# Folded norm sums, a need-first order on two engines, vectors loaded first and last outputs stored per tile, in a two-layer streaming encoder

## The diff under test

- `arrange` gives each operation a `need`: the record number of the earliest matmul that depends on it, directly or through others. On VectorE and ScalarE the ready operation with the smallest need goes first; the other engines keep the record order.
- A NormJob with `fold` adds the upper 64 partitions of the sum of squares to the lower 64 and the reverse (two ScalarE copies across the halves, one GpSimd add), puts the high part on partitions 0 to 63 and the remainder on 64 to 127, and sums with one matmul instead of two. Of the 34 jobs that go through these matmuls 30 are folded; the third mixer group of layer 0 and the first three of layer 1 are not.
- The DMA of layer 0's vectors (`pv`) is issued before the first loads of the input.
- In the last FFN group of layer 1 each output tile is stored by its own DMA, alternating between the queues of SyncE and ScalarE, instead of one DMA for two tiles.

```diff
--- before.py
+++ after.py
@@ -31,7 +31,7 @@
 class _Op:
     __slots__ = ("eng", "fn", "reads", "writes", "kind", "stream", "is_output", "eidx", "sidx",
                  "waits", "signal", "sig", "K", "epoch", "gidx", "chain", "alias",
-                 "preds", "after", "succ", "left", "cost", "table", "size", "shared", "start", "end", "span", "half", "then")
+                 "preds", "after", "succ", "left", "cost", "table", "size", "shared", "start", "end", "span", "half", "then", "need")
 
 
 class _Probe:
@@ -231,6 +231,8 @@
                 p.succ.append(op)
             for p in op.after:
                 p.then.append(op)
+        for op in reversed(self.ops):
+            op.need = op.gidx if op.eng == "pe" else min((q.need for q in op.succ), default=len(self.ops))
         free = {e: 0.0 for e in self.ENGS}
         pend = {e: [] for e in self.ENGS}
         table, halves = None, False
@@ -247,7 +249,7 @@
                     t = max(t, p.end + (TO_PE if op.eng == "pe" else TO_OTHER))
             for p in op.after:
                 t = max(t, p.start + p.cost)
-            pend[op.eng].append((t, op.gidx, op))
+            pend[op.eng].append((t, op.need if op.eng in ('dve', 'act') else op.gidx, op.gidx, op))
 
         def done(ops):
             for q in ops:
@@ -290,9 +292,9 @@
                 continue
             e = self.ENGS[e]
             half = e == "pe" and halves
-            pick = min((x for x in pend[e] if x[0] <= t), key=lambda x: (half and not x[2].half, x[1]))
+            pick = min((x for x in pend[e] if x[0] <= t), key=lambda x: (half and not x[3].half, x[1], x[2]))
             pend[e].remove(pick)
-            op = pick[2]
+            op = pick[3]
             if op.table is not None and op.table != table:
                 t += TABLE
                 table = op.table
@@ -763,8 +765,9 @@
         class NormJob:
 
 
-            def __init__(self, src, src_res, segs, dst, dres, l, ni, zero=None, lead0=0, keep=None):
+            def __init__(self, src, src_res, segs, dst, dres, l, ni, zero=None, lead0=0, keep=None, fold=True):
                 self.keep = keep
+                self.fold = fold
                 self.src, self.src_res, self.segs, self.dst, self.dres = src, src_res, segs, dst, dres
                 self.l, self.ni, self.zero, self.lead0 = l, ni, zero, lead0
                 self.A = min(s[0] for s in segs)
@@ -809,8 +812,16 @@
                 if self.keep is not None:
                     return
                 A, B = self.A, self.B
-                copy("pool", nhl[:, 0, A:B], sqx[0][:, A:B], ["sqx0"], ["nh"])
-                tt("pool", nhl[:, 1, A:B], sqx[0][:, A:B], nhl[:, 0, A:B], ALU.subtract, ["sqx0", "nh"], ["nl"])
+                if not self.fold:
+                    copy("pool", nhl[:, 0, A:B], sqx[0][:, A:B], ["sqx0"], ["nh"])
+                    tt("pool", nhl[:, 1, A:B], sqx[0][:, A:B], nhl[:, 0, A:B], ALU.subtract, ["sqx0", "nh"], ["nl"])
+                    return
+                for h in range(2):
+                    act(sqx[1][64 - h * 64:128 - h * 64, A:B], sqx[0][h * 64:64 + h * 64, A:B], ACTF.Copy, ["sqx0"], ["sqx1"])
+                tt("pool", sqx[0][:, A:B], sqx[0][:, A:B], sqx[1][:, A:B], ALU.add, ["sqx0", "sqx1"], ["sqx0"])
+                copy("pool", nhl[:, 1, A:B], sqx[0][:, A:B], ["sqx0"], ["nl"])
+                tt("pool", nhl[:, 0, A:B], sqx[0][:, A:B], nhl[:, 1, A:B], ALU.subtract, ["sqx0", "nl"], ["nh"])
+                act(nhl[0:64, 0, A:B], nhl[0:64, 1, A:B], ACTF.Copy, ["nl"], ["nh"])
 
             def root(self):
                 A, B = self.A, self.B
@@ -818,8 +829,9 @@
                     bk = self.bk
                 else:
                     bk = PB.get()
-                    mm(psb[:, bk, A:B], ones[:, :], nhl[:, 0, A:B], True, False, ["nh", "ones"], pr(bk))
-                    mm(psb[:, bk, A:B], ones[:, :], nhl[:, 1, A:B], False, True, ["nl", "ones"], pr(bk))
+                    mm(psb[:, bk, A:B], ones[:, :], nhl[:, 0, A:B], True, self.fold, ["nh", "ones"], pr(bk))
+                    if not self.fold:
+                        mm(psb[:, bk, A:B], ones[:, :], nhl[:, 1, A:B], False, True, ["nl", "ones"], pr(bk))
                 self.bk = bk
                 act(psb[:, bk, A:B], psb[:, bk, A:B], ACTF.Ln, pr(bk) + ["epst"], pr(bk), bias=epst[:, 0:1], scale=1.0)
                 act(psb[:, bk, A:B], psb[:, bk, A:B], ACTF.Exp, pr(bk), pr(bk), scale=-0.5)
@@ -1434,7 +1446,12 @@
                             stt(xs[i][:, hh, a:b], psb[:, bks[c], a:b], s, xs[i][:, hh, a:b], ALU.mult, ALU.add,
                                 pr(bks[c]) + [f"xs{i}", "hvt"], [f"xs{i}"])
                     PB.put(bks[c])
-                    if hh == 1:
+                    last = l == 1 and g is fg[1][-1]
+                    if last:
+                        for (a, b, t) in g.osegs:
+                            dma(out[2 * p + hh, :, t - HALO:t - HALO + b - a], xs[i][:, hh, a:b], [f"xs{i}"], [], f"xs{i}", True,
+                                eng="act" if hh else "sp")
+                    elif hh == 1:
                         d = None
                         for (a, b, t) in g.osegs:
                             to = t if l == 0 else t - HALO
@@ -1451,9 +1468,9 @@
         mg = [mixer_groups(l) for l in range(2)]
         fg = [ffn_groups(l) for l in range(2)]
 
-        def mix_norm(l, G, keep=None):
+        def mix_norm(l, G, keep=None, fold=True):
             src, sr = (xT, res_none) if l == 0 else (x1, res_of("x1"))
-            return NormJob(src, sr, G.nsegs, G.X[0], G.X[1], l, 0, lead0=G.lead0, keep=keep)
+            return NormJob(src, sr, G.nsegs, G.X[0], G.X[1], l, 0, lead0=G.lead0, keep=keep, fold=fold)
 
         def fold_pool(l, g):
             br = wv("brp", 4)
@@ -1498,12 +1515,12 @@
                      reads=[wraw[l][1], f"pv{l}"], writes=[f"wpt{l}"])
 
         G0, G1, G2 = mg[0][0:3]
-        nj2 = mix_norm(0, G2)
+        nj2 = mix_norm(0, G2, fold=False)
         ast["eng"] = "dve"
+        dma(pv[:, 0:PVL], pvec[:, 0:PVL], [], ["pv0"], "c0", eng="sp")
         nj0.load(0, eng="sp")
         nj0.load(2, eng="sp")
         dma(hvt[:], hv_d, [], ["hvt"], "c1", eng="sp")
-        dma(pv[:, 0:PVL], pvec[:, 0:PVL], [], ["pv0"], "c0", eng="sp")
         nj1.load(0, eng="sp")
         nj1.load(2, eng="sp")
         dma(invc[:], invc_d, [], ["invc"], "c4", eng="sp")
@@ -1683,7 +1700,7 @@
                 if i + 1 < NFG:
                     job = ffn_norm(l, fs[i + 1])
                 elif l == 0:
-                    first, job = mix_norm(1, mg[1][0]), mix_norm(1, mg[1][1])
+                    first, job = mix_norm(1, mg[1][0], fold=False), mix_norm(1, mg[1][1], fold=False)
                 else:
                     job = None
 
@@ -1721,7 +1738,7 @@
                     if job is not None:
                         job.root()
                         job.scales()
-                ffn_down(l, g, before, mix_norm(1, mg[1][2]) if end else None, begin_1() if end else ())
+                ffn_down(l, g, before, mix_norm(1, mg[1][2], fold=False) if end else None, begin_1() if end else ())
         assert not castq
         S.emit()
     return nc
```

## What the kernel has to compute

```python
def rms_norm(x, g):
    y = xf * lax.rsqrt(jnp.mean(xf * xf, axis=-1, keepdims=True) + EPS)
    return (y * g).astype(x.dtype)

def trunk_layer(x, ...):
    xn = rms_norm(x, norm_mix)
    q, k, v, pin, gates = split(xn @ w_in)
    a = sliding_window_attention(rms_norm(q), rms_norm(k), v, sinks)
    pl = pool_mixer(pin)                      # trailing means, w_pool, pool_scale
    g = sigmoid(gates + gate_bias)
    x = x + (g[0] * (a @ w_br_attn) + g[1] * (pl @ w_br_pool)) @ w_out
    h = causal_depthwise_conv3(rms_norm(x, norm_ffn) @ w_up)
    x = x + (gelu(h_gate) * h_value) @ w_down
```

## The kernel as it stood

| | before |
|---|---|
| time, median of 3 runs | 3297.81 us (3297.19 to 3302.41) |
| the profiled execution, its own time | 3297.83 us |
| its span on the slowest core (all cores) | 3296.2 us (3286.7 to 3296.2) |
| TensorE busy with matmuls | 3242.6 us, 98% |
| VectorE, ScalarE, GpSimd busy | 2133.8, 1569.0, 1009.3 us |
| mean DMA rate | 97 GB/s |
| granted TensorE clock, mean of the cores | 0.995 to 0.998 of full speed |
| chain that ended last | PE 93%, DMA 3%, DVE 2%, issue 1%, ACT 1% |

### Profiler output for the unedited kernel

How to read it: one execution, slowest core, us unless ns; L and a number is a source line. 1 busy time by engine, 2 the same in 40 slices (tenths; PEclk the granted TensorE clock), 3 DMA queues, 4 the chain that set the end, 5 groups by cost and what they waited for, 6 DMA issues and landing times.

```text
span 3296.2 us, 53679 instructions; the slowest of 8 cores (3286.7 to 3296.2 us)
## 1 busy us (share of the span) xinstructions
PE 3242.6 (98%) x17682; PEld 1597.9 (48%) x17835; DVE 2133.8 (65%) x3379; ACT 1569.0 (48%) x2557; POOL 1009.3 (31%) x1151
## 2 busy tenths in 40 slices
PE   6999999999999999999999999999999999999999
PEld 3544444444444444444444444444455555555554
DVE  4656655657766776677656565665568666686665
ACT  4544444425544554446545444443346544465443
POOL 4232222115432343224342222221233332233211
PEclk9999999999999999999999999999999999999999
DMA  9565554555332334223426222222641122111211
GB/s 199 105 128 116 116 116 103 117 190 172 86 103 83 73 75 111 85 68 68 155 81 158 79 77 77 77 77 105 212 137 49 50 69 69 41 52 47 69 47 46
DMA packets 147617, 320.44 MB, mean 97 GB/s; under 512 B 26352, under 2 KB 85520, under 8 KB 140624
## 3 DMA queue, kind: packets, MB, share of 16 engines
q1 hardware_dynamic: 132896, 211.67, 20.6%
q0 software_dynamic: 6592, 56.79, 11.3%
q10 hardware_dynamic: 7856, 48.53, 4.3%
HBM read 304.18 MB, written 115.41 MB: 127 GB/s over the span
## 4 chain that ended last, share of the span: by engine, by line
PE 93%; DMA 3%; DVE 2%; issue 1%; ACT 1%; SPq 0%; POOL 0%; ACTq 0%; DVEq 0%; POOLq 0%
PE psb L674 91%; PE psb L680 2%; DMA xsl<-xT 1%; DMA sph<-sph 1%; DVE xn L692 1%; DMA xsl<-x 0%; PE psb L1189 0%; DVE tg L692 0%; ACT psb L686 0%; DVE PT L689 0%; SPq L699 0%; DMA atok<-wpt 0%; ACT L686 0%; POOL win L689 0%; DVE xsl L692 0%
## 5 line engine op out<-in xcount | busy, mean ns | idle before, releaser
L674 PE MATMUL psb<-xn,w_up 128*128 128x482 bf16 (+3 forms) x6336 | 1259.2, 362 | 0.0
L674 PEld LDWEIGHTS psb<-xn,w_up 128*128 128x128 bf16 x6336 | 620.0, 98 | 635.9
L689 POOL TENSOR_TENSOR actT<-ug,uv 128x480 bf16<-128x480 f32 (+3 forms) x360 | 424.8, 1180 | 1101.8 <-ACT ug L686 959.9
L692 DVE SCALAR_TENSOR_TENSOR ug<-psb,pv,ug 128x480 f32<-128x480 f32 (+3 forms) x792 | 557.6, 704 | 122.2 <-ACT ug L686 43.5
L674 PE MATMUL psb<-actT,w_dn 128*128 128x480 bf16 (+3 forms) x3168 | 634.5, 361 | 0.1
L692 DVE SCALAR_TENSOR_TENSOR uv<-psb,pv,uv 128x480 f32<-128x480 f32 (+3 forms) x792 | 556.9, 703 | 64.7 <-ACT uv L686 15.0
L686 ACT ACTIVATE ug<-psb,pv 128x480 f32<-128x480 f32 (+3 forms) x396 | 291.0, 735 | 543.3 <-PE psb L674 532.9
L674 PE MATMUL psb<-xn,w_eg 128*128 128x512 bf16 x1985 | 459.9, 379 | 4.2 <-DVE tg L692 2.1
L674 PEld LDWEIGHTS psb<-actT,w_dn 128*128 128x128 bf16 x3168 | 309.3, 98 | 313.6
L686 ACT ACTIVATE uv<-psb,pv 128x480 f32<-128x480 f32 (+3 forms) x396 | 292.1, 738 | 187.0 <-PE psb L674 186.5
L686 ACT ACTIVATE tg<-psb,hgb 128x512 f32<-128x512 f32 (+2 forms) x288 | 185.4, 649 | 326.8 <-PE psb L674 312.3
(11 more groups left out here) (169 smaller groups left out, 2554.3 us busy)
## 6 DMA issues: line engine op xcount, KB each, us to landing
wb<-wun POOLq DMA_DIRECT2D x42, 1024.0 KB, 10.6
xsl<-x SPq DMA_DIRECT2D x68, 512.0 KB, 6.1
xm<-xsl SPq DMA_DIRECT2D x64, 512.0 KB, 5.2
xsl<-xT SPq DMA_DIRECT2D x58, 512.0 KB, 6.4
w_up<-wb ACTq DMA_DIRECT2D x22, 1024.0 KB, 6.5
xsl<-xm SPq DMA_DIRECT2D x28, 482.0 KB, 7.4
xsl<-xm SPq DMA_DIRECT2D x28, 480.0 KB, 5.1
x<-xsl SPq DMA_DIRECT2D x28, 480.0 KB, 3.7
```

What stands on the lines that cost most here:

```text
L674: S.op("pe", lambda e: e.matmul(out=out, lhsT=lhsT, rhs=rhs, start=start, stop=stop), reads=reads, writes=writes)
L689: S.op(eng, lambda e: e.tensor_tensor(out=out, in0=a, in1=b, op=op), reads=reads, writes=writes)
L692: S.op("dve", lambda e: e.scalar_tensor_tensor(out=out, in0=a, scalar=s, in1=b, op0=op0, op1=op1), reads=reads, writes=writes)
```

## A guess before measuring

TensorE was taken to bound the kernel, busy for 3242.6 of 3296.2 us. The terms 6.3 + 0.7 + 3, with 0 for the vectors, made 10 us won: 3288 us, range 3280 to 3297.

## Timing with the edit

Run time stayed within half a per cent, down by 0.3%.

The changed kernel took 3289.72 us (median of 8 runs, lowest 3288.35), the kernel before, on the same chip, 3303.9 us (lowest 3297.19). Some of these runs were disturbed on one die; the ratio of the undisturbed ones is 0.997, with a 95% interval of 0.996 to 0.9979, and that is the figure to go by: 0.3%, about 9.9 us. The profiled execution took 3288.52 us, with spans of 3277.0 to 3287.0 us on its cores.

What follows compares the result with a forecast made beforehand.

Steps and rivals of the forecast that it cites:

- the fold: In 30 norm jobs, one matmul fewer each on TensorE's path: 3.6 us for FFN plus 2.7 us for mixer, 6.3 us.
- the smaller last stores: At the kernel's end, a one-tile store carries half the bytes of a two-tile store: an estimated 0.7 us less.
- the order: Need-first scheduling wins back part of TensorE's 53.6 idle us, in the head and at the change of layers: 3 us.
- the vectors: In the head, loading them first spares one short wait and delays the first input by about as much: 0.
- a removed matmul is worth its busy time over its count: In TensorE's full pipeline, a matmul adds 0.20 us at FFN width and 0.22 us at 512 columns.
- The longer chain: Norm jobs' added ScalarE copies and GpSimd add count nothing: engines half idle, sum ready several microseconds before its matmul.
- the rival: Copies and add (2.9 us) come late or FFN drains starve: 15 us cost at 30 jobs, 3306 us; slower 0.11.
- The 53.6 us: TensorE's idle time in the 3296.2 us span: 25.8 in the first 80, the rest short waits between stages.

## Review

### Why the prediction was right

The forecast was 3288 us, with 10 us won: 6.3 by the fold, 0.7 by the smaller last stores, 3 by the order, nothing by the vectors. Measured were 3289.72 us and a ratio of 0.997 (0.996 to 0.9979), 9.9 us. That interval goes from 6.9 to 13.2 us, so the agreement of the sums doesn't by itself confirm the parts.

**The main cause is the fold: 30 matmuls fewer on an engine that has hardly a gap.** With the fold put alone into the kernel before, the ratio was 0.9981 (0.9971 to 0.9991), 6.3 us; with all but the fold it was 0.9992 (0.9982 to 1.0002), 2.6 us. TensorE's idle time on a core with every matmul record is 39.1 of 3292.4 us before, and none of it lies in the FFN stages. On that core the matmuls of the norm sums fell from 68 with 19.6 us busy to 38 with 13.3 us, which is 0.21 us for each one removed. Eight folded jobs lie in each FFN stage (from its first to its last up-projection), and with the fold, alone or with the rest, these stages were 1.5 to 1.6 us shorter (930.4 to 928.8 or 928.9, 889.1 to 887.5), 0.2 us each; without it they were 930.5 and 889.1. The step "a removed matmul is worth its busy time over its count (0.20 to 0.22 us), not its mean duration (0.36 to 0.38 us)" was the right one; by mean durations the forecast would have been 11 us for the fold.

The Trainium skill, TensorE: Matmul & The Clock Gate, "Step-by-step: what each phase is for", says that a stream of matmuls is spaced by the columns streamed, since one's drain overlaps the next one's fill, and gives 216 ns for 512 columns. The trace agrees to about 2%: 225.9 us over 1024 matmuls of `w_out` is 221 ns.

**The longer chain costs nothing, as forecast.** The prediction counted nothing for it, since the sum would be ready several microseconds before its matmul; the rival was that two copies, an add and a copy more would come late. With the whole change ScalarE's last copy of each job (into `nhl`, the tile with high part and remainder) took about 0.6 us, as this group of core 5 shows (count: min/median/max ns, first to last start):

```profile
L688 ACT ACTIVATE nhl<-nhl x30: 580/600/617, 171.5 to 3106.6; 64x512 bf16<-64x512 bf16 x12, 64x482 bf16<-64x482 bf16 x8, 64x460 bf16<-64x460 bf16 x8, 64x468 bf16<-64x468 bf16 x1
```

The copy that comes closest to its matmul on that core is the first (start us, us, operation):

```profile
171.47 0.62 ACT L688 ACTIVATE nhl<-nhl 64x512 bf16<-64x512 bf16 x1
184.55 0.38 PE L676 MATMUL psb<-nhl,ones_s 128*128 128x512 bf16 x1
```

It ends 12.5 us ahead; the other 29 end 16 to 45 us ahead, and on core 1 it is the same. TensorE's waits of core 5 (releaser: us in total, times, longest) begin as follows, and none of the thirteen entries is a wait on the norm sum:

```profile
PE psb L676 <- DVE sqx L691: 9.7, 1, 9.7
PE psb L676 <- DVE xn L694: 6.5, 4, 3.6
PE psb L682 <- ACT srt L688: 4.4, 2, 3.3
```

The first is a wait for the squares of the first input, which TensorE sums; the others lie nearly all in the head and at the change of layers. Two other cores have one wait of 0.9 us on `nhl`, in the head, where the job isn't folded; core 1 of the kernel before has such a wait of 1.0 us. And ScalarE (48% to 49%) and GpSimd (31% to 32%) took the work into their idle time.

**The end: 0.7 us forecast, 0.9 measured.** From the last up-projection to the end, 37.9 us became 37.0 on the median core, and 36.8 to 37.2 against 37.7 to 38.0 on all of them. The gain comes from the stores: this stage took 36.9 to 37.2 us (medians) in all four kernels that store per tile, whatever else they have, and 37.9 to 38.2 in the four that don't; a last store of 225 KB landed in about 2.0 us, one of 450 KB in 2.8.

**The order: 3 us forecast, 2.6 us measured alone (ratio 0.9992, 0.998 to 1.0004), but not in the place that was named.** The prediction had the order win back idle time, in the head and at the change of layers. What shows on most cores is the mixer of layer 0, which that step didn't name: with the order alone it went from 594.45 to 593.3 us, and in the changed kernel it takes 591.8 us where it takes 592.9 with only the order of before put back. On the change of layers the order shows nothing clear (704.5 before, 704.65 with the order alone). And TensorE's idle time didn't fall: on a core with every record it was 39.1 us before, 38.7 with the whole change, 39.0 with the order alone. In the mixer stage of that core it was 0.04 us before, so there was nothing idle to win; busy time fell from 594.06 to 593.30 us with the order alone, for the same 3390 matmuls at a granted clock of 1.00. The win there is in busy time, as matmuls that follow each other more closely. The Trainium skill, Trainium Kernel Development and Optimization, "Performance Expectations", calls matmul busy time a bad metric for how close a kernel is to roofline, because matmuls are pipelined; this stage agrees, since it was busy to 0.04 us and still became 0.8 us shorter on that core.

So the step failed in its mechanism and place, and that its size came out near 3 us is luck as far as these runs show: the interval goes from 6.6 us won to 1.3 us lost, and on top of the other three parts the order was worth 6.3 us (3.6 us won without it, 9.9 with it, each known to some 3 us either way).

**The idle time was read too high.** The 53.6 us came from the slowest core, whose trace has 17682 matmul records beside 17835 weight loads. On a core with all 17835 it was 39.1. The estimate of 3 us was a guess at a part of this idle time and not worked out from it, so the error didn't reach the sum.

**The vectors: 0 forecast, unsettled.** The prediction was that loading layer 0's vectors first spares a wait and delays the first input by about as much. Loaded first, they delay the first projection matmul from 20.8 to about 22 us, in every kernel that has them first. By themselves they gave a ratio of 1.0007 (0.9996 to 1.0017); taken back out of the changed kernel they left 0.9982 (0.9971 to 0.9994) against its 0.997. With the order of before (record order) but everything else changed, the ratio was 0.9989 (0.998 to 0.9998), 3.6 us won where 7 were expected, and the missing part lay ahead of the first gate matmul. Fold, order and vectors each put alone into the kernel before give 6.3 + 2.6 - 2.3 us, with the end 7.5 of the 9.9; the first three each have an interval of 3 to 4 us either way. Whether vectors and order help each other there, or one draw of the loads differs from another, these runs don't settle: the first gate matmul of layer 0 spreads over 5 us and more between the cores of one execution. In the chain of waits of core 5, after, the two longest pieces of the first 120 us are loads (start, us, what):

```profile
4.76 27.63 DMA sph<-sph
34.69 31.71 DMA xsl<-xT
```

They are 59 of the first 66 us; on the slowest core before they were 26.7 and 31.9 us. The second, a part of the input of the third mixer group, goes with much of the spread. In each of the eight profiled kernels the cores that have it among the longest pieces came later to the first gate matmul, by 1.6 us in the median in the kernel before and by up to 8.3 us in the others. It is on four or five of the eight cores in every kernel but the changed one, and there on one. So part of what the changed kernel's profile gains in the head (4.15 us in the stage before the first gate matmul) may be a draw of this load; one profiled execution of each kernel can't tell that from an effect of the change.

### What to carry to other kernels

Where TensorE runs without gaps, price a removed matmul by busy time over count, find the idle lanes of slower engines that can prepare its operand, and check only that the longer chain still ends before its matmul. Cut the profile into stages at first and last starts of a tile's matmuls and read them on all cores: a stage that repeats to 0.1 us shows 1.5 us that the time itself can barely resolve, and a head that spreads by 5 us shows nothing below that. In such a head, compare first which load the chain of each core hangs on. Count matmul records against weight loads before calling the rest of the span idle.

### What was not expected of the hardware

- ScalarE's copies over 64 partitions (460 to 512 columns) took 600 ns in the median, as long as its squares over 128 partitions (599 ns in the mean): half the lanes didn't make them shorter.
- One load of 111 KB ahead of the first input on the queue delayed the landing of that input by about 1.5 us on core 0 (first square at 9.25 instead of 7.71 us).
